# Four value tiles moved into another stage as three rounded passes, and index units in other places

## The chip, the cores and the metric

One core of a Trainium2 chip runs the whole program. The metric is the device time of one execution in microseconds (us). The engines are PE (TensorE matmul; PEld is its weight load), DVE (VectorE), ACT (ScalarE), POOL (GpSimd) and SP (SyncE, which issues the DMAs).

## The reference, cut to what matters

The program computes two model blocks in a row. The change touches the first block's projections of the tokens `h` (16 meta tokens and 1024 others, width 1024):

```python
proj = h @ w_in[l]
(q_a, c_kv, q_idx, k_idx, w_idx, gate_a,
 q_h, f_h, i_h, gate_h) = jnp.split(proj, IN_OFFSETS, axis=-1)
a = dsa_attention(q_a..., rms_norm(c_kv, kv_norm_g[l]), q_idx..., k_idx, w_idx, rel_bias, w_uk[l], w_uv[l])
r = hgrn2(q_h, f_h, i_h, lb_all[l])
```

`c_kv` is the latent (128 wide), `w_idx` four more columns, `q_idx` and `k_idx` the index queries and keys (from which the 256 best keys of each query are found), `i_h` the values of the recurrence (512 wide), `q_h`, `f_h` and `gate_h` its queries, forget gates and output gates (512 each). Only the block's rows behind the meta tokens are returned.

## The kernel before, in words

The kernel is a list of stages with a barrier of all engines behind each, so a stage lasts until its last engine and its last DMA are done. Every engine has its own instruction stream, written out by hand in `nc.Block()`; it is executed in order, and semaphores (`wait_ge`, `then_inc`) join the streams. All tiles lie at fixed places of one arena. The change touches the first stage and the third.

**Stage 1, `stage_spectra_tokens`** (0 to 326 us). Its main loop runs over eight sequences k = 0 to 7 of a Fourier transform of filters. In each, PE makes filter products (`hidden_out`, L883 and L884, four quarters for the next sequence), DVE multiplies them by a decay (L707) and folds them (`fold_even`, L425 to L436; `fold_odd`, L448 to L460), PE multiplies the folds by matrices (`group`, L892, even groups in part 0, odd groups in part 1), ACT copies each group (L812) and SP stores it, 256 KB each (L627). `Y`, which the folds write, has one buffer: `fold_even` of a sequence waits for the even groups of the sequence before, `fold_odd` for its odd groups. Filter products of quarters 0 and 1 stand ahead of a sequence's even groups on PE, those of 2 and 3 ahead of its odd groups; they use two pairs of banks and so wait for L707.

Between these stand units of other work on PE, at places given by tables. `token_products(t)` makes, for one of nine token tiles, the latents (L847, 132 columns, bank 6) and the values (L848, 512 columns, bank 7) in eight steps of 32 bit products. `take_latent` on DVE (L654 to L657) and `copy_values` on ACT (L749) empty the banks, and SP stores the values to DRAM (`vN`). `AT_START` and `AT_MIDDLE` say in which sequence and part each t stands. `index_product(u)` (L861, u = 0 to 5, eight 512 column products each) stands at start and middle of sequences 6 and 7, and two of them (`INDEX_END`) behind the last group.

**Stage 2, `stage_index_scores`** (326.8 to 356 us) is not changed.

**Stage 3, `stage_features`** (356 to 528 us). Two things run side by side:

- DVE searches thresholds with `select_top_keys`: 31 counting passes, four blocks each on DVE (L1082), while ACT counts two more blocks in each pass (`count_pass`, L1152). A pass starts with the candidates of DVE (L1111, L1112) and ends with DVE reading ACT's counts (L1116, L1117).
- PE makes twelve feature tiles m (queries 0 to 3, forget gates 4 to 7, output gates 8 to 11), each a meta unit (L1252, 16 columns, 32 bit) and two units of 512 tokens. These use weights and tokens split into a rounded part and a rest, three products each (`split_product`, L313 to L315). Weights come with `WeightStream`: loaded by SP, rounded by ACT (`W.round`, L2003), their rest made by POOL (`W.rest`, L2009). ACT takes tile m (`take(m)`, L1276) behind counting pass 3m and rounds the weights of m + 2 there. Two sets of three banks alternate. At the stage's start DVE and POOL make the rest of the tokens (L1218).

## Time and profile before

| | us |
|---|---|
| median of 3 runs | 2781.78 (2776.38 to 2785.12) |
| the profiled execution | 2778.38 |
| its span in the profile | 2776.6 |

| engine | busy us | share |
|---|---|---|
| PE | 2532.0 | 91% |
| DVE | 1896.1 | 68% |
| ACT | 1004.1 | 36% |
| POOL | 919.4 | 33% |

The profile is one execution as recorded by the hardware profiler. A share over the whole span is an average over stages with different limits; for a change in two stages, their own stretches and timelines are read. A PE record is longer than the time between two starts, since matmuls are pipelined; costs are read from one start to the next. A 32 bit product is recorded as two instructions.

### The profile page before, as it was taken

To read this page: it belongs to the slowest core of one execution; us is meant where nothing else is said; L and a number is where in the kernel's file an instruction comes from. 1 tells how busy PE (TensorE), PEld (TensorE's weight loads), DVE (VectorE), ACT (ScalarE), POOL (GpSimd) and SP (SyncE) were. 2 spreads that over 40 slices of the span, in tenths; PEclk is the share of its full clock that TensorE was granted. 3 is DMA by queue.
4 is the path that set the end of the run, shared out by engine and by line. 5 is a ranking of instruction groups with operands and counts; after the bars stand their busy time and mean duration, and the time that the engine had idled before them with its cause. 6 is when DMAs were issued, how large, how long until landed. Compare 5 with 4: busy or idle time off the path is not lost. (4 is left out here: it accounts for less than half of the span.)

```text
span 2776.6 us, 30856 instructions
## 1 busy us (share of the span) xinstructions
PE 2532.0 (91%) x11245; PEld 1843.3 (66%) x11245; DVE 1896.1 (68%) x3035; ACT 1004.1 (36%) x1839; POOL 919.4 (33%) x664
## 2 busy tenths in 40 slices
PE   6999989987999998899999999989999997887777
PEld 3444468885565776677878999977788883333365
DVE  7788399987885576478307777756754416999744
ACT  2121447314443434454345555544322220111132
POOL 0000032462331675856322212146422222221244
PEclk9999999998999998999999999999999998999978
DMA  6122201300011332367463222134211124111053
GB/s 201 68 84 84 85 32 39 128 2 8 31 61 77 117 101 90 133 234 252 143 231 84 60 66 61 48 107 160 91 54 46 46 76 169 58 49 34 31 197 106
DMA packets 100936, 259.84 MB, mean 94 GB/s; under 512 B 9410, under 2 KB 28876, under 8 KB 96306
## 3 DMA queue, kind: packets, MB, share of 16 engines
q1 hardware_dynamic: 100786, 257.86, 27.4%
q8 instruction: 91, 1.49, 0.2%
q14 instruction: 59, 0.48, 0.1%
HBM read 199.05 MB, written 58.78 MB: 93 GB/s over the span
## 5 line engine op out<-in xcount | busy, mean ns | idle before, releaser
L313 PE MATMUL psum<-part,part 128*128 128x512 f32 (+1 forms) x2176 | 841.9, 387 | 40.2 <-POOL part L2009 20.3
L2009 POOL TENSOR_TENSOR part<-arena,part 128x512 fp32r<-128x512 f32 (+1 forms) x322 | 456.4, 1427 | 1121.1 <-ACT part L2003 1120.6
L314 PE MATMUL psum<-part,part 128*128 128x512 f32 (+1 forms) x2176 | 818.7, 376 | 0.0
L315 PE MATMUL psum<-part,part 128*128 128x512 f32 (+1 forms) x2176 | 816.6, 375 | 0.0
L313 PEld LDWEIGHTS psum<-part,part 128*128 128x128 f32 x2176 | 415.2, 191 | 133.3 <-POOL part L2009 33.2
L315 PEld LDWEIGHTS psum<-part,part 128*128 128x128 f32 x2176 | 414.8, 191 | 80.5
L314 PEld LDWEIGHTS psum<-part,part 128*128 128x128 f32 x2176 | 415.6, 191 | 78.5 <-issue 2.9
L2003 ACT ACTIVATE part<-arena 128x512 fp32r<-128x512 f32 (+1 forms) x322 | 195.9, 621 | 327.4 <-PE psum L315 254.2
L2849 DVE TENSOR_REDUCE arena<-psum 128x1 f32<-128x1280 f32 x64 | 95.4, 1491 | 102.4 <-PE psum L2801 102.4
L3334 PE MATMUL psum<-arena 128*128 128x512 f32 x320 | 144.9, 616 | 18.9 <-DVE arena L3377 18.9
L3322 PE MATMUL psum<-arena 128*128 128x512 f32 x256 | 121.6, 635 | 35.3 <-DMA arena<-in_dft_fwd 13.4
L2898 ACT ACTIVATE part<-psum 128x512 fp32r<-128x512 f32 (+1 forms) x192 | 93.5, 522 | 144.6 <-PE psum L2810 144.6
L3349 ACT ACTIVATE arena<-psum 128x512 f32<-128x512 f32 x64 | 35.0, 604 | 285.4 <-DVE arena L3406 135.3
L2862 DVE TENSOR_TENSOR part<-psum,part 128x512 fp32r<-128x512 f32 (+1 forms) x192 | 109.1, 596 | 37.9 <-ACT part L2898 37.9
L3334 PEld LDWEIGHTS psum<-arena 128*128 128x128 f32 x320 | 63.0, 198 | 100.6 <-issue 98.6
L892 PE MATMUL psum<-arena 128*128 128x512 f32 x272 | 121.4, 599 | 2.9 <-DVEq L430 2.0
L3322 PEld LDWEIGHTS psum<-arena 128*128 128x128 f32 x256 | 51.4, 205 | 104.9 <-issue 87.3
L3482 POOL TENSOR_TENSOR arena<-arena 128x512 f32<-128x512 f32 x32 | 44.8, 1400 | 225.6 <-DVE arena L3377 225.6
L1916 POOL TENSOR_TENSOR arena<-arena 128x256 f32<-128x256 f32 x56 | 76.9, 1373 | 127.7 <-DVE arena L1934 115.5
L3137 DVE TENSOR_SCALAR arena<-arena 128x511 f32<-128x511 f32 (+1 forms) x48 | 29.9, 623 | 121.0 <-ACT arena L3116 120.9
L1082 DVE TENSOR_SCALAR_CACHE_REDUCE arena<-arena 128x384 bf16<-128x384 f32 (+4 forms) x136 | 103.4, 817 | 0.0
L2810 PE MATMUL psum<-arena 128*128 128x128 f32 x640 | 91.0, 273 | 5.2 <-DVE part L2862 2.7
(361 smaller groups left out, 4234.0 us busy)
## 6 DMA issues: line engine op xcount, KB each, us to landing
arena<-in_ada_w SPq DMA_DIRECT2D x24, 1024.0 KB, 5.7
arena<-in_w_hy SPq DMA_DIRECT2D x40, 512.0 KB, 3.5
scratch_spec<-arena SPq DMA_DIRECT2D x68, 256.0 KB, 2.0
arena<-scratch_spec SPq DMA_DIRECT2D x12, 1024.0 KB, 5.3
arena<-in_w_gate SPq DMA_DIRECT2D x16, 512.0 KB, 3.3
arena<-in_w_out SPq DMA_DIRECT2D x16, 512.0 KB, 3.3
arena<-in_w_mgate SPq DMA_DIRECT2D x16, 512.0 KB, 4.0
arena<-in_w_mout SPq DMA_DIRECT2D x16, 512.0 KB, 4.1
```

The lines of the kernel that those rows point to most:

```text
L313: nc.tensor.matmul(acc, a_hi, b_hi, start=start, stop=False)
L314: nc.tensor.matmul(acc, a_hi, b_lo, start=False, stop=False)
L315: return nc.tensor.matmul(acc, a_lo, b_hi, start=False, stop=stop)
L892: last = mm(K.bank(4 + n % 2), mats[:, m * P:(m + 1) * P], Y[:, y, :], start=(q == 0), stop=(q == 1))
L1082: last = v.tensor_scalar(acts.junk_dve[:, blocks[n]], x[:, blocks[n]], against if isinstance(against, float) else against[:, n:n + 1], 0.0 ...
L2003: self.K.nc.scalar.activation(self.hi[i % 2][:, c], self.raw[i % 2][:, c], ACT.Copy).then_inc(self.rounded, 1)
L2009: self.K.nc.gpsimd.tensor_tensor(self.lo[s][:, c], self.raw[s][:, c], self.hi[s][:, c].bitcast(F32), ALU.subtract).then_inc(self.split, 1)
L2849: v.reduce_max(top[:, i % 2:i % 2 + 1], K.psum[:, at:at + LC], AX_X).then_inc(topped, 1)
L2862: v.tensor_tensor(pT_lo[g % 2][:, k0:k0 + cnt, cols], chunk_bank(n, cnt).rearrange("p (k n) -> p k n", n=P), pT_hi[g % 2][:, k0:k0 + cnt, ...
L2898: a(pT_hi[g % 2][:, k0:k0 + cnt, cols], chunk_bank(n, cnt).rearrange("p (k n) -> p k n", n=P), ACT.Copy)\
L3322: last = nc.tensor.matmul(K.bank(4 * (g % 2) + b), fwd[:, m * P:(m + 1) * P], tile(it, PAIRS[n], part), start=(part == 0), stop=(part == 1))
L3334: last = nc.tensor.matmul(K.bank(u % 8), inv[:, m * P:(m + 1) * P], tile(it, r, part), start=(q == 0), stop=(q == len(blocks) - 1))
```

## The change

- In stage 1 the values of token tiles 5 to 8 are no longer made; their latents are. Tiles 5 to 8 and the six index units stand in other places: tiles 6, 7 and 8 at the middle of sequence 3 and the start and middle of 4; index units at start and middle of sequences 5, 6 and 7, none behind the last group.
- In stage 3 the values of these four tiles are made as split products behind feature tile 3 (`late_products`, 4 tiles x 8 steps x 3 products), in banks 2, 5, 6 and 7. Their weights (2 MB) are loaded at the stage's start, rounded by ACT behind passes 1, 2, 4 and 5, and their rest is made by POOL. ACT copies the four results behind passes 14 and 15, and SP stores them.
- Meta units are left for the forget gates alone (m = 4 to 7). Nothing reads the meta columns of the other eight.
- ACT takes tiles 0 to 7 behind passes 0, 3, 6, 9, 18, 21, 25 and 28, and tiles 8 to 11 behind all passes. The bias product (L1242) stands ahead of tile 5.

```diff
@@ stage_spectra_tokens
-    AT_START = {1: 3, 2: 4, 3: 5, 4: 6, 5: 7}
-    AT_MIDDLE = {0: 2, 5: 8}
-    INDEX_START, INDEX_MIDDLE, INDEX_END = {6: [0], 7: [2]}, {6: [1], 7: [3]}, [4, 5]
+    AT_START = {1: 3, 2: 4, 3: 5, 4: 7}
+    AT_MIDDLE = {0: 2, 3: 6, 4: 8}
+    INDEX_START, INDEX_MIDDLE = {5: 0, 6: 2, 7: 4}, {5: 1, 6: 3, 7: 5}
...
+                early = t < EARLY_VALUES
                 if t:
                     pe.wait_ge(c_ev, t)
-                    pe.wait_ge(i_ev, t)
+                    if early:
+                        pe.wait_ge(i_ev, t)
...
-                    last_i = mm(K.bank(7)[0:n, :], hT[:, k, at:at + n], wi_tiles[k], start=(k == 0), stop=(k == 7))
+                    if early:
+                        last_i = mm(K.bank(7)[0:n, :], hT[:, k, at:at + n], wi_tiles[k], start=(k == 0), stop=(k == 7))
...
-            for u in INDEX_END:
-                index_product(u)
+EARLY_VALUES = 5
...
@@ stage_features
-    UNITS = [(m, j) for m in range(12) for j in (2, 0, 1)]
+    with_meta = lambda m: 4 <= m < 8
+    UNITS = [(m, j) for m in range(12) for j in ((2, 0, 1) if with_meta(m) else (0, 1))]
...
+    LATE = range(EARLY_VALUES, 9)
+    LATE_BANKS = (2, 5, 6, 7)
...
+    TAKEN_AT = {0: 0, 3: 1, 6: 2, 9: 3, 18: 4, 21: 5, 25: 6, 28: 7}
...
+            sp.dma_start(values_raw, dram["w_i"]).then_inc(wv_in, 16)
...
             for m in range(2, 12):
-                sp.wait_ge(products, 3 * (m - 2) + 1)
+                if with_meta(m - 2):
+                    sp.wait_ge(products, unit_at[m - 2, 2] + 1)
                 W.load(sp, m)
+                if m == 6:
+                    for i, t in enumerate(LATE):
+                        sp.wait_ge(late_ev, i + 1)
+                        sp.dma_start(dram["vN"][:, t, :], late_values[:, i, :]).then_inc(late_out, 16)
...
+            def late_products():
+                for k in range(8):
+                    pe.wait_ge(wv_split, k + 1)
+                    for i, t in enumerate(LATE):
+                        at = P * (t - 1)
+                        last = split_product(nc, K.bank(LATE_BANKS[i]), h_hi[k][:, at:at + P],
+                                             h_lo[:, k, META + at:META + at + P], values_hi[k], values_lo[k],
+                                             start=(k == 0), stop=(k == 7))
...
             for u, (m, j) in enumerate(UNITS):
+                if u == unit_at[4, 2]:
+                    late_products()
...
+                if (m, j) == (4, 2):
+                    pe.wait_ge(late_ev, 1)
+                if (m, j) == (5, 2):
+                    pe.wait_ge(late_ev, 3)
...
             for i in range(31):
                 acts.count_pass(act, i)
-                if i % 3 == 0:
-                    take(i // 3)
+                if i in TAKEN_AT:
+                    take(TAKEN_AT[i])
+                if i in (1, 2, 4, 5):
+                    if i == 1:
+                        act.wait_ge(wv_in, 16)
+                    for k in {1: (0, 1), 2: (2, 3), 4: (4, 5), 5: (6, 7)}[i]:
+                        nc.scalar.activation(values_hi[k], values_raw[:, k, :], ACT.Copy).then_inc(wv_rounded, 1)
+                if i in (14, 15):
+                    for n in {14: (0, 1), 15: (2, 3)}[i]:
+                        act.wait_ge(late_mm, 4)
+                        nc.scalar.activation(late_values[:, n, :], K.bank(LATE_BANKS[n]), ACT.Copy).then_inc(late_ev, 1)
...
-            take(11)
+            for m in range(8, 12):
+                take(m)
...
+                for k in {2: range(4), 3: range(4, 8)}.get(m, []):
+                    pool.wait_ge(wv_rounded, k + 1)
+                    nc.gpsimd.tensor_tensor(values_lo[k], values_raw[:, k, :], values_hi[k].bitcast(F32), ALU.subtract)\
+                        .then_inc(wv_split, 1)
```

## Rows read from the trace of the kernel before

**Rows 1.** The page, part 1: busy time of the engines.

```profile
PE 2532.0 (91%) x11245; PEld 1843.3 (66%) x11245; DVE 1896.1 (68%) x3035; ACT 1004.1 (36%) x1839; POOL 919.4 (33%) x664
```

**Rows 2.** By stretch: us; PE, PEld, DVE, ACT, POOL busy (x); PEclk; DMA, GB/s.

```profile
153.60:204.00 50.40, 47.96 (x149) 25.18 (x148) 42.32 (x49) 14.22 (x24) 0.00 (x0) 1.00 0.23 87
...
311.30:326.80 15.50, 13.91 (x33) 5.89 (x31) 0.00 (x0) 1.79 (x3) 0.00 (x0) 1.00 0.09 33
...
388.00:446.30 58.30, 56.11 (x275) 46.46 (x276) 52.14 (x164) 45.78 (x82) 14.25 (x10) 0.97 0.11 37
446.30:528.90 82.60, 77.23 (x368) 63.74 (x367) 78.61 (x235) 50.69 (x100) 17.51 (x14) 0.98 0.08 26
```

**Rows 3.** Timeline of PE, stage 1: start, us, line, tiles, count, idle before.

```profile
146.76 7.03 PE L892 MATMUL psum<-arena 128*128 128x512 f32 x16
153.62 0.39 PE L847 MATMUL psum<-arena 128*128 128x132 f32 x2
153.85 1.02 PE L848 MATMUL psum<-arena 128*128 128x512 f32 x2
154.71 0.39 PE L847 MATMUL psum<-arena 128*128 128x132 f32 x2
...
204.00 7.03 PE L892 MATMUL psum<-arena 128*128 128x512 f32 x16
...
245.60 7.03 PE L861 MATMUL psum<-arena 128*128 128x512 f32 x16
252.07 0.79 PE L883 MATMUL psum<-part,part 128*128 128x512 f32 x1
```

**Rows 4.** Timeline of DVE in stage 1.

```profile
140.53 1.22 DVE L460 SCALAR_TENSOR_TENSOR arena<-arena 128x1024 f32<-128x1024 f32 x1
...
161.63 0.16 DVE L654 TENSOR_SCALAR arena<-psum 128x4 f32<-128x4 f32 x1 [4.02 <-PE psum L847]
...
171.12 1.22 DVE L460 SCALAR_TENSOR_TENSOR arena<-arena 128x1024 f32<-128x1024 f32 x1
...
190.88 0.16 DVE L654 TENSOR_SCALAR arena<-psum 128x4 f32<-128x4 f32 x1 [2.13 <-PE psum L847]
...
199.11 1.23 DVE L460 SCALAR_TENSOR_TENSOR arena<-arena 128x1024 f32<-128x1024 f32 x1
```

**Rows 5.** The page, part 6: DMA issues, count, KB each, us to landing.

```profile
scratch_spec<-arena SPq DMA_DIRECT2D x68, 256.0 KB, 2.0
```

**Rows 6.** Timeline of PE in stage 3.

```profile
374.24 1.85 PE L1252 MATMUL psum<-arena 128*128 128x16 f32 x16
375.94 0.48 PE L313 MATMUL psum<-part,part 128*128 128x512 f32 x1
...
389.21 1.96 PE L1252 MATMUL psum<-arena 128*128 128x16 f32 x16 [1.90 <-ACT arena L1276]
392.14 0.54 PE L313 MATMUL psum<-part,part 128*128 128x512 f32 x1 [0.98 <-POOL part L2009]
...
395.87 0.40 PE L313 MATMUL psum<-part,part 128*128 128x512 f32 x1
...
431.48 1.85 PE L1252 MATMUL psum<-arena 128*128 128x16 f32 x16
...
444.39 1.85 PE L1252 MATMUL psum<-arena 128*128 128x16 f32 x16
```

**Rows 7.** Timeline of ACT in stage 3: the end of pass 14, and the last copy.

```profile
448.35 0.19 ACT L1152 ACTIVATION_READ_ACCUMULATOR arena<-arena 128x1 f32 x1
...
525.19 0.60 ACT L1276 ACTIVATE arena<-psum 128x512 f32<-128x512 f32 x1 [4.92 <-PE psum L315]
```

**Rows 8.** Timeline of DVE: the close of pass 13, and the next stage's start.

```profile
445.46 0.17 DVE L1116 TENSOR_TENSOR arena<-arena 128x6 f32<-128x6 f32 x1 [1.41 <-ACT arena L1152]
...
528.89 5.77 DVE L1396 TENSOR_SCALAR arena<-arena 128x2048 f32<-128x2048 f32 x2 [1.06 <-PEq L100]
```

**Rows 9.** Line 1218: duration ns min/median/max, first and last start, forms.

```profile
L1218 DVE TENSOR_TENSOR part<-arena,part x10: 687/1768/1779, 356.5 to 369.5; 128x512 fp32r<-128x512 f32 x10
L1218 POOL TENSOR_TENSOR part<-arena,part x6: 1728/1736/1743, 360.6 to 369.0; 128x512 fp32r<-128x512 f32 x6
```

More of the change, by code:

```diff
@@ L534, in stage_spectra_tokens @@
               for part, groups in enumerate((EVEN_PART[s], ODD_PART[s])) for p, comp in groups]
-    AT_START = {1: 3, 2: 4, 3: 5, 4: 6, 5: 7}
-    AT_MIDDLE = {0: 2, 5: 8}
-    INDEX_START, INDEX_MIDDLE, INDEX_END = {6: [0], 7: [2]}, {6: [1], 7: [3]}, [4, 5]
-    VALUES_STORED = {r: [t for t in range(9) if t % 2 == r] for r in range(2)}
+    AT_START = {1: 3, 2: 4, 3: 5, 4: 7}
+    AT_MIDDLE = {0: 2, 3: 6, 4: 8}
+    INDEX_START, INDEX_MIDDLE = {5: 0, 6: 2, 7: 4}, {5: 1, 6: 3, 7: 5}
     CHUNKS = [(0, 272), (272, 656), (656, E)]
@@ L613, in _ @@
                         store_values(AT_MIDDLE[k])
-                    if part and k == 5:
-                        sp.wait_ge(i_mm, 9)
+                    if part and k == 3:
+                        sp.wait_ge(i_mm, EARLY_VALUES)
                         load_index(0)
@@ L630, in _ @@
             for r in range(2):
-                sp.wait_ge(v_out[r], 16 * len(range(r, 9, 2)))
+                sp.wait_ge(v_out[r], 16 * len(range(r, EARLY_VALUES, 2)))
             sp.wait_ge(latents_out, 16 * 3)
@@ L774, in copy_index @@
                 act.wait_ge(idx_mm, u + 1)
-                if u == 0:
-                    for r in range(2):
-                        act.wait_ge(v_out[r], 16 * len(VALUES_STORED[r]))
                 a(K.qk_idx[:, u // 2, (u % 2) * HALF:(u % 2 + 1) * HALF], K.bank(6 + u % 2), ACT.Copy).then_inc(idx_ev, 1)
@@ L794, in _ @@
                     a(rstd[0:META, 0:1], rstd[0:META, 0:1], ACT.Sqrt).then_inc(root, 1)
-                for u in INDEX_START.get(k, []):
-                    copy_index(u)
+                if k in INDEX_START:
+                    copy_index(INDEX_START[k])
                 for part in range(2):
@@ L799, in _ @@
                         copy_values(AT_MIDDLE[k])
-                    for u in INDEX_MIDDLE.get(k, []) if part else []:
-                        copy_index(u)
+                    if part and k in INDEX_MIDDLE:
+                        copy_index(INDEX_MIDDLE[k])
                     if part and k == 7:
@@ L857, in index_product @@
                 else:
-                    pe.wait_ge(i_ev if u else c_ev, 9)
+                    pe.wait_ge(*((i_ev, EARLY_VALUES) if u else (c_ev, 9)))
                 pe.wait_ge(idx_in[m % 2], 16 * (m // 2 + 1))
@@ L907, in _ @@
                     token_products(AT_START[k])
-                for u in INDEX_START.get(k, []):
-                    index_product(u)
+                if k in INDEX_START:
+                    index_product(INDEX_START[k])
                 if k < 7:
@@ L923, in _ @@
                     turn_latents()
-                for u in INDEX_MIDDLE.get(k, []):
-                    index_product(u)
+                if k in INDEX_MIDDLE:
+                    index_product(INDEX_MIDDLE[k])
                 for n, p, comp in groups_of(k, 1):
                     group(k, n, p, comp)
-            for u in INDEX_END:
-                index_product(u)
+EARLY_VALUES = 5
 HT = 1024
@@ L1201, in stage_features @@
     SPAN = [(META, HALF), (META + HALF, HALF)]
-    UNITS = [(m, j) for m in range(12) for j in (2, 0, 1)]
+    with_meta = lambda m: 4 <= m < 8
+    UNITS = [(m, j) for m in range(12) for j in ((2, 0, 1) if with_meta(m) else (0, 1))]
+    unit_at = {unit: u for u, unit in enumerate(UNITS)}
+    through = lambda m: unit_at[m, 1] + 1
     S = K.sem
@@ L1206, in stage_features @@
     W = WeightStream(K, "features", [(dram["w_f"][m, :, :], D) for m in range(12)],
-                     [[(products, 3 * m + 3)] * 2 for m in range(12)], (29648, 30672), (48880, 49904), (50928, 51952),
+                     [[(products, through(m))] * 2 for m in range(12)], (29648, 30672), (48880, 49904), (50928, 51952),
                      early=2)
@@ L1214, in stage_features @@
     bias_out = S("bias_in_dram")
+    values_hi = [K.split_view(FEAT + 4 * E + HALF * k, HALF) for k in range(8)]
+    values_lo = [K.split_view(FEAT + 4 * E + 8 * HALF + HALF * k, HALF) for k in range(8)]
+    values_raw = K.view(FEAT + 4 * E + 8 * HALF, 8 * HALF).rearrange("p (k n) -> p k n", k=8)
+    late_values = K.view(FEAT + 4 * E + 12 * HALF, 4 * HALF).rearrange("p (t n) -> p t n", t=4)
+    LATE = range(EARLY_VALUES, 9)
+    LATE_BANKS = (2, 5, 6, 7)
+    wv_in, wv_rounded, wv_split = S("value_weights_loaded"), S("value_weights_rounded"), S("value_weights_split")
+    late_mm, late_ev, late_out = S("late_value_products"), S("late_values_copied"), S("late_values_stored")
+    TAKEN_AT = {0: 0, 3: 1, 6: 2, 9: 3, 18: 4, 21: 5, 25: 6, 28: 7}
     def rest_of_h(eng, ops, k, j, sem):
@@ L1243, in _ @@
                                      stop=True).then_inc(bias_mm, 1)
-                if m >= 2:
-                    pe.wait_ge(emptied, u - 5)
-                    if j == 2:
-                        pe.wait_ge(W.loaded[m % 2], 16 * (m // 2))
+                if (m - 2, j) in unit_at:
+                    pe.wait_ge(emptied, unit_at[m - 2, j] + 1)
+                if j == 2:
+                    pe.wait_ge(W.loaded[m % 2], 16 * (m // 2))
                 if j == 0:
@@ L1272, in take @@
             def take(m):
-                for q, j in enumerate((2, 0, 1)):
+                for j in (2, 0, 1) if with_meta(m) else (0, 1):
                     n, at = (META, L) if j == 2 else (HALF, j * HALF)
-                    act.wait_ge(products, 3 * m + q + 1)
+                    act.wait_ge(products, unit_at[m, j] + 1)
                     nc.scalar.activation(K.feat[:, m, at:at + n], K.bank(3 * (m % 2) + j, n), FUNC[m]).then_inc(emptied, 1)
```

18 lines of the change are left out of this document (12 added, 6 removed).

## Prediction

> **What bounds the kernel now.** The page first: TensorE (PE) is busy 91% of the span and VectorE (DVE) 68% [rows 1], but the change touches two stages only, so the reading is by stage. The table by stretch shows PE almost solid in the spectra stage, and in its last 15.5 us alone, while DVE has nothing left to do; in the features stage PE and DVE are both near full [rows 2]. The timelines say who is last. The spectra stage runs on PE from sequence 5 on; in sequences 2 to 4 a chain on DVE is nearly as long. In the features stage the last product ends at 525.2 and its copy at 525.8, while DVE ends its search at 527.8 and the next stage starts DVE work at 528.89, 1.06 us later [rows 7, 8]. So DVE closes the features stage and PE has about 2 us of slack in it. What leaves the spectra stage is gain as far as DVE lets it be; what enters the features stage costs nearly in full.
>
> **Spectra stage, what goes.** Within a token tile, the 132 column products start 1.09 us apart, the 512 column one 0.23 us after its partner [rows 3]: so 0.23 us for a latent product and 0.86 for a value product. Four tiles (t = 5 to 8) drop 4 x 8 x 0.86 = 27.4 us on PE; a tile of latents alone is 8 x 0.23 = 1.8 us. That such products alone keep this rate no row shows; the 16 column products of the features stage, weight load and all, take 0.21 [rows 6], and at 0.39, the length of one record, the four tiles would take 5.2 us more, mostly under the DVE chain below. I take 1.8. The four evictions on ScalarE (ACT) and their 256 KB stores hang on no one.
>
> How much of 27.4 arrives? Walk from 153.62, the end of sequence 2's odd groups. Before, DVE waited 4.02 us for tile 5's latents [rows 4]; now they are there at 155.4, so sequence 3's last fold ends at 168.4 instead of 172.34. PE is idle by then (latents 1.8, half of the next filter products 1.8, even groups 6.9, latents 1.8: 166.0), and its next filter products wait for DVE's. In sequence 2 the same situation took 5.0 us from the end of L460 (141.75) to the odd groups at 146.76 [rows 3, 4]; so 173.4. The next DVE round took 28.0 us (L460 of sequence 3 to that of 4), 2.1 of it waiting for latents [rows 4]; take off 2.1, add 0.7 for one more latent taken there and 1.3 for filter products that now come after a DVE wait: 27.9, ending at 196.3. PE's odd groups of sequence 4 start at 201.3, against 204.00 before [rows 3]: of the two value tiles dropped by then (13.7 us) 2.7 arrive. From there PE is bound by its own work: odd groups 6.9, index unit and filter half 8.7, even groups 6.9 (223.8), a short wait for DVE's product (sequence 5's last fold ends at 222.8) to 226.3, index unit 6.9, odd groups 6.9, then 61.6 us of units as before (index units 2 to 5 of 6.9, groups, filter products 3.9, transposes 1.1): 301.6, where before PE ended at 325.1. The index units are only moved, 6.5 us from one's start to the next filter product [rows 3] and 6.9 before work of the same type. They need latents (taken by 203.5) and, from the third on, the copy two back, which precedes by several us. Moving them fills sequences 5 to 7 and removes the lone pair at the end. But that pair covered something: the last spectrum tile now is copied (0.6 us) and stored (2.0 us to land [rows 5]) with nothing beside it, and SyncE waits for that. Before, the seam was one copy. So the next stage starts 23.5 - 2.0 = **21.5 us earlier**. Bounds: 18 if PE's clock, which falls when it idles in sequences 3 and 4, also slows a run of groups and latents run slow; 25.4 (27.4 - 2.0) if DVE never held PE.
>
> **Features stage, PE.** Split products start 0.23 us apart, a unit of 24 takes 5.55, so 11.1 per weight tile m; the meta unit takes 1.70, and one m with it 12.9 [rows 6]. The change adds 4 value tiles of 24: 22.2 us, and drops eight meta units, 13.6 us. If that were all, +8.6. Three things make it more:
> - Meta units of m = 0, 1, 2 and 3. That of 0 stood before the first weights were split, and those of 1 and 2 before m = 2's weights, which come from ACT and GpSimd (POOL) after counting pass 0 (PE waits at 389.21 and 392.14 [rows 6]). Dropping them makes PE wait longer, to 392.0 again. Only m = 3's is won here.
> - The gate. m = 2 runs from 392.0 to 405.4 (with its nine slow products), m = 3 to 416.5; weights are ready both times. The value products run 416.5 to 438.7; their weights (2 MB loaded at the stage's start, rounded after passes 1, 2, 4, 5, split by POOL by about 420, eight 1.7 us pieces [rows 9]) are in time, as k = 7 is wanted at 436. Then unit (4, 2) wants bank 2, which ACT copies only after pass 14, and PE takes units in order. Pass 14 ended on ACT at 448.5 [rows 7].
> - ACT takes m = 8 to 11 only after pass 30; two banks per tile and weights rounded there, ready by 521 for m = 10: PE is later than that, so this costs nothing unless PE is early.
>
> When does pass 14 end now? DVE and ACT pace the passes. Added: 1.15 us of rounding after pass 4, where DVE already waited for ACT. Removed: the 1.41 us that DVE waited in pass 13 for ACT (table load and take at pass 12) [rows 8]; it goes to pass 18. Collisions: DVE's pieces of L1218 took 1.77 us beside POOL and 0.69 alone [rows 9]; eight more POOL pieces fall into passes 1 to 5 and DVE makes four tiny operations per pass. None hit: 0. Each holds DVE by 0.85: 6.8. I take 2, because a piece of 1.7 us meets a 0.8 us group in a 3.7 us pass about every other time and for half its length. So 448.5 + 1.7, plus a copy 0.6: 450.8, PE idle for 12 us. The clock is then low: after the 3 us gap before m = 2 the products up to 395.87 came 0.43 apart [rows 6], 1.9 us lost; the same here.
>
> From 450.8: m = 4 in 2.0 + 11.1 + 1.8 = 14.9 (465.7), m = 5 with the bias product 13.3 (479.0), m = 6 and 7 25.8 (504.7), m = 8 to 11 44.4 (549.1), copy 0.6. Weights for these are rounded at passes 18, 21, 25 and 28 (before, near 467, 479, 495, 507) and split 3 to 5 us later, in time each. SyncE's load of m = 6 now stands ahead of the four value stores, and m = 7's behind them (about 460), wanted at 482: covered. DVE ends near 529, no longer last. Next stage at 549.7 + 1.06 = 550.7 instead of 528.89: **21.8 us longer**. Bounds: 18 (no collisions, no clock loss), 27 (every collision). The idle 12 us is the item: without it the stage would grow by 10.
>
> **Sum.** -21.5 + 21.8 = +0.3. Profiled execution: 2778.38 with a span of 2776.6, becoming 2778.7; the median of the runs shown, 2781.78, is 3.4 above it, so I forecast 2782. The stages between and behind are unchanged.
>
> A rule speaks to the collision term: the Trainium skill, "GPSIMD Engine Reference", section 1 (Specifications), says GpSimd shares its SBUF interfaces with VectorE and contends with instructions that have two SBUF inputs or a 2-port mode. By that rule only some tiny operations and the fold of the low halves would be held, the counting passes not; the trace agrees so far (L1218, two inputs, 1.77 against 0.69 us). It would put the term nearer to 2 than 6.8.
>
> **Rivals.**
> - *The gate is shorter than I read, or DVE does not hold PE in sequences 3 and 4 (faster).* If PE arrived at (4, 2) just as the banks are free and lost nothing else, features would cost 10 and the total be 2771; if all 27.4 of spectra arrived, 2778. For it: the products are ready at 438.7. Against: the copies stand behind pass 14 in ACT's order, and passes are paced by DVE. 15%.
> - *Collisions hold DVE and so the gate (slower).* POOL's eight pieces delay each pass they touch; everything after pass 14 moves with it one to one: 6.8 in place of 2 gives +4.8; with spectra at its low end of 18, +8.3: 2790. It decides once pass 14 ends after about 453. For it: 1.77 against 0.69 us [rows 9]. Against: the counting itself is not slowed in the trace. 17%.
> - *The value products aren't ready by pass 14 (the change doesn't do what it says).* If the split weights came late, ACT would wait inside the passes and DVE with it; it needs 12 us of delay against 438.7. Each further us costs one. 3%, within the slower ones.
>
> **How the numbers follow.** A measurement of this kernel can tell 0.3%, 8.3 us. The balanced case, 68%, spans -25.4 + 18 = -7.4 to -20 + 27 = +7, that is 2774 to 2789: all within 0.3%. The range takes in the two rivals' near halves: 2770 to 2791. Faster 0.15, same 0.68, slower 0.17.
>
> **What would show it.** Right: the index-scores stage starts near 305.3; no index product stands behind the last groups; PE idles about 12 us before the first 16 column product of m = 4, which starts near 451; the last split product of features ends near 549 and DVE is done 20 us earlier. Wrong: DVE still folding at 290 in the spectra stage, ACT waiting for value products inside the passes, or DVE closing the features stage.

## The result, and the profile after

| | before | after |
|---|---|---|
| median of 8 runs, us | 2782.00 (2776.38 to 2785.12) | 2793.49 (2790.28 to 2798.39) |
| the profiled execution | 2778.38 | 2794.81 |
| its span | 2776.6 | 2793.0 |

The ratio after to before is 1.0042, 95% interval 1.0031 to 1.0054: the change makes the kernel slower by 0.42%, 11.5 us. The forecast was 2782 and its range ended at 2791. The page's busy times hardly move; the row answers to [rows 1]:

```profile
PE 2524.5 (90%) x11149; PEld 1843.8 (66%) x11149; DVE 1907.6 (68%) x3035; ACT 1008.2 (36%) x1839; POOL 918.7 (33%) x672
```

Where the two traces part, by the starts of the stages:

| | before | after | after - before |
|---|---|---|---|
| stage 2 (index scores) starts | 326.9 | 305.6 | -21.2 |
| stage 3 (features) starts | 356.5 | 334.4 | -22.1 |
| stage 4 (`stage_hgrn`) starts | 528.9 | 533.5 | +4.6 |
| stage 5's first product | 656.0 | 670.0 | +14.0 |

So the shift is -22.1 us in front of stage 3 (-21.2 in stage 1, -0.8 in stage 2, which is unchanged), +26.7 in stage 3, and +9.4 in stage 4, which the change doesn't touch. Behind it the two traces differ by 2 or 3 us more, in a stretch of the attention where this execution of after had a lower granted clock (0.87 in its first 100 us, before 0.92); no run singles that out.

**Stage 1** is as forecast to 0.3 us. The timeline of after: start in us, us of the record, engine, line, operation, tiles, shape, count, and in brackets the idle time before it with what ended it (as in [rows 3]).

```profile
200.84 1.61 PE L894 MATMUL psum<-arena 128*128 128x512 f32 x3
...
294.55 7.03 PE L894 MATMUL psum<-arena 128*128 128x512 f32 x16
...
305.64 1.67 PE L999 MATMUL psum<-arena 64*128 64x384 f32 x8 [4.06 <-PEq L100]
```

Sequence 4's odd groups start at 200.84 (forecast 201.3), the last group ends at 301.6 (301.6), the next stage's PE work begins at 305.6 (305.3). No index product stands behind the last group.

**Stage 3** by stretch: us; PE, PEld, DVE, ACT, POOL busy (x); PEclk; DMA, GB/s, as in [rows 2]. Then the timeline of PE and of ACT around the gate, and the last copy (before: [rows 6, 7]).

```profile
416.00:428.50 12.50, 3.33 (x15) 2.39 (x13) 11.77 (x41) 7.08 (x13) 0.00 (x0) 0.78 0.00 1
428.50:445.00 16.50, 13.98 (x51) 11.86 (x52) 15.95 (x45) 8.45 (x16) 0.00 (x0) 0.65 0.29 95
445.00:531.90 86.90, 86.90 (x401) 70.82 (x399) 63.68 (x191) 47.40 (x89) 20.46 (x16) 1.00 0.10 31
```

```profile
370.01 0.76 PE L313 MATMUL psum<-part,part 128*128 128x512 f32 x1 [6.61 <-POOL part L2059]
...
430.39 1.06 ACT L1328 ACTIVATE arena<-psum 128x512 f32<-128x512 f32 x2
...
431.02 3.60 PE L1288 MATMUL psum<-arena 128*128 128x16 f32 x16 [11.68 <-ACT arena L1328]
434.45 0.77 PE L313 MATMUL psum<-part,part 128*128 128x512 f32 x1
435.02 0.63 PE L314 MATMUL psum<-part,part 128*128 128x512 f32 x1
...
532.05 0.60 ACT L1312 ACTIVATE arena<-psum 128x512 f32<-128x512 f32 x1 [4.93 <-PE psum L315]
```

The gate is there. PE waits 11.68 us for the late copies behind pass 14 (forecast 12), the meta unit that follows takes 3.6 us instead of 1.85, and 13 split products come 0.43 us apart instead of 0.23, at a granted clock of 0.65 over that stretch. Behind 445 PE has no gap in 86.9 us, and DVE has been done for 21 us when the next stage starts.

**Stage 4** is where the forecast had nothing. Its first rows on DVE, POOL and PE in after (before: [rows 8] for DVE, the rest below):

```profile
533.51 7.50 DVE L1446 TENSOR_SCALAR arena<-arena 128x2048 f32<-128x2048 f32 x2 [21.02 <-PEq L100]
...
533.50 6.43 POOL L1517 TENSOR_TENSOR arena<-arena 128x2048 f32<-128x2048 f32 x2 [18.59 <-POOLq L100]
...
538.24 3.14 PE L1564 MATMUL psum<-arena 128*128 128x128 f32 x13 [6.23 <-DVE arena L1446]
```

The same rows of the kernel before:

```profile
529.21 4.36 POOL L1467 TENSOR_TENSOR arena<-arena 128x2048 f32<-128x2048 f32 x1 [18.58 <-POOLq L100]
...
530.17 2.08 PE L1514 MATMUL psum<-arena 128*128 128x128 f32 x8 [5.01 <-DVE arena L1396]
```

Before, DVE started its two key pieces 0.32 us ahead of POOL, the first took 1.23 us, and PE began 1.28 us into the stage. After, POOL is 0.01 us ahead, DVE's first piece takes 4.67 us, and PE begins after 4.7. Then comes the level loop: seven levels of eight chunks, for each of which PE makes scores, DVE copies them by mask (L1414, after: L1464) and multiplies the queries (L1417, L1467), and POOL multiplies the keys (L1476, L1526). From the stage's start to the last masked copy it takes 69.2 us before and 75.5 after: 6.3 of the stage's 9.4 us. The other 3.1 lie behind the loop, where no run separates a cause; that part takes 57.6 to 61.3 us in the traces of all the kernels here, and doesn't follow the length of the loop. A stretch of the loop before, and one after:

```profile
571.28 6.64 POOL L1476 TENSOR_TENSOR arena<-arena 128x256 f32<-128x256 f32 x7
...
572.22 0.47 DVE L1417 TENSOR_TENSOR arena<-arena 128x256 f32<-128x256 f32 x1
572.54 0.79 DVE L1414 COPY_PREDICATED arena<-arena,psum 128x512 f32<-128x512 int32 x1
573.16 0.48 DVE L1417 TENSOR_TENSOR arena<-arena 128x256 f32<-128x256 f32 x1
573.49 0.80 DVE L1414 COPY_PREDICATED arena<-arena,psum 128x512 f32<-128x512 int32 x1
```

```profile
580.94 6.30 POOL L1526 TENSOR_TENSOR arena<-arena 128x256 f32<-128x256 f32 x9
581.18 0.72 DVE L1464 COPY_PREDICATED arena<-arena,psum 128x512 f32<-128x512 int32 x1
581.80 0.85 DVE L1467 TENSOR_TENSOR arena<-arena 128x256 f32<-128x256 f32 x1
582.57 0.72 DVE L1464 COPY_PREDICATED arena<-arena,psum 128x512 f32<-128x512 int32 x1
583.19 0.84 DVE L1467 TENSOR_TENSOR arena<-arena 128x256 f32<-128x256 f32 x1
```

Read the spacing of the masked copies. Before it is 0.95 us, with one piece of POOL (6.64 / 7 = 0.95) in each. After it is 1.38, with two of POOL (0.70 each), and DVE's product takes 0.84 instead of 0.47. The same program runs in two interleavings, that is, orders in which the pieces of the two engines follow each other. I call a spacing of 1.1 us or more slow: of the 55 spacings of the loop one is slow before and 14 are after, 10 of them one behind the other. A single one of 1.18 or 1.19 us, among the first nine, stands in every kernel; it is the one of before.

### The profile page after: what moved, and what is told of

The parts are those of the page before. It is cut to its first block and busy times, and to the rows that moved or that the text cites. A ratio compares the mean times of both kernels' runs of the same rounds, so it can differ in the third digit from the quotient of the medians.

```text
span 2793.0 us, 30654 instructions
## 1 busy us (share of the span) xinstructions
PE 2524.5 (90%) x11149; PEld 1843.8 (66%) x11149; DVE 1907.6 (68%) x3035; ACT 1008.2 (36%) x1839; POOL 918.7 (33%) x672
## 5 line engine op out<-in xcount | busy, mean ns | idle before, releaser
L313 PE MATMUL psum<-part,part 128*128 128x512 f32 (+1 forms) x2208 | 854.9, 387 | 57.3 <-POOL part L2059 35.5
L314 PE MATMUL psum<-part,part 128*128 128x512 f32 (+1 forms) x2208 | 831.3, 376 | 0.0
L315 PE MATMUL psum<-part,part 128*128 128x512 f32 (+1 forms) x2208 | 829.6, 376 | 0.0
L313 PEld LDWEIGHTS psum<-part,part 128*128 128x128 f32 x2208 | 421.3, 191 | 154.2 <-POOL part L2059 42.2
L315 PEld LDWEIGHTS psum<-part,part 128*128 128x128 f32 x2208 | 420.9, 191 | 82.1
L314 PEld LDWEIGHTS psum<-part,part 128*128 128x128 f32 x2208 | 421.9, 191 | 80.2 <-issue 3.0
L1966 POOL TENSOR_TENSOR arena<-arena 128x256 f32<-128x256 f32 x56 | 76.9, 1373 | 130.8 <-DVE arena L1984 115.4
```

The costliest lines, as they stand in the source:

```text
L313: nc.tensor.matmul(acc, a_hi, b_hi, start=start, stop=False)
L314: nc.tensor.matmul(acc, a_hi, b_lo, start=False, stop=False)
L315: return nc.tensor.matmul(acc, a_lo, b_hi, start=False, stop=stop)
```

## The experiments

All times are medians, and each ratio is against runs of the kernel before made beside them (its medians: 2781.2 to 2784.4). "Loop" is from stage 4's start to the start of the last masked copy.

### The two stages apart

e3 has stage 1 of the change and stage 3 of before, so that the values of token tiles 5 to 8 are made nowhere; e4 has stage 1 of before and stage 3 of the change. In the code one function of the one kernel stands in the other:

```diff
 e3: the kernel before, in stage_spectra_tokens
-    AT_START = {1: 3, 2: 4, 3: 5, 4: 6, 5: 7}
-    AT_MIDDLE = {0: 2, 5: 8}
+    AT_START = {1: 3, 2: 4, 3: 5, 4: 7}
+    AT_MIDDLE = {0: 2, 3: 6, 4: 8}
...
+                    if early:
+                        last_i = mm(K.bank(7)[0:n, :], hT[:, k, at:at + n], wi_tiles[k], start=(k == 0), stop=(k == 7))
```

> Stage 1 as changed, stage 3 as before. The values of token tiles 5 to 8 aren't computed anywhere (older tiles are stored in their place), so the time is read without them. By my sums stage 2 starts 21 us earlier than before, stage 3 is closed by VectorE again, and the stages behind are as before: 2782 - 21.5 = 2760.5. Rival: the stages behind are longer whenever what precedes them shifts, whoever closes stage 3: 2765 to 2773.

> Stage 1 as before (all values there), stage 3 as changed (values of tiles 5 to 8 made a second time). Stage 3 took 199.0 us in the changed kernel against 172.4: +26.7. If only that counts, 2782 + 26.7 = 2808.7. If the new stage 3 also brings the longer recurrence stage with it (Theory A), 2814 to 2820.

e3: 2760.34 us, ratio 0.9912 (0.9897 to 0.9927); stage 2 starts at 305.6, stage 4 at 507.0, 21.9 early, and its loop takes 69.2 as before. e4: 2814.83, ratio 1.0112 (1.0098 to 1.0126); by its trace stage 3 is 26.0 us longer than before (198.4), and stage 4 another 9.0 (136.1), with a loop of 75.2. So stage 1 gives its 21 us (with stage 2 behind it 22), and stage 3's new form costs more than itself. The long loop comes with the new stage 3 and not with the new stage 1.

### The gate in stage 3

```diff
-    TAKEN_AT = {0: 0, 3: 1, 6: 2, 9: 3, 18: 4, 21: 5, 25: 6, 28: 7}
+    TAKEN_AT = {0: 0, 3: 1, 6: 2, 9: 3, 16: 4, 19: 5, 22: 6, 26: 7, 29: 8}
...
-                    for n in {14: (0, 1), 15: (2, 3)}[i]:
+                    for n in {12: (0, 1), 13: (2, 3)}[i]:
```

> The changed kernel with ScalarE copying the four late value tiles behind counting passes 12 and 13 instead of 14 and 15, and taking tiles 4 to 8 behind passes 16, 19, 22, 26 and 29. If the gate is what makes stage 3 long, PE's idle time before the meta unit of m = 4 falls from 11.7 to about 4 us, stage 3 ends 9 us earlier and the kernel takes about 2784.5. Rival: the weights of m = 6 to 11 become late instead (rounded behind passes), and it wins under 3 us.

2783.20 us, ratio 1.0001 (0.9993 to 1.0010). PE's first meta unit:

```profile
422.04 3.60 PE L1288 MATMUL psum<-arena 128*128 128x16 f32 x16 [4.15 <-ACT arena L1328]
```

The wait is 4.15 us instead of 11.68 and stage 3 takes 191.8 us instead of 199.1. The gate's place, and not PE's own work, set its length; 7.3 us of it come back at once by copying two passes earlier. Its loop in stage 4 is still 74.8.

The other part of the change's stage 3, meta units for gates alone, put into the kernel before:

```diff
-    UNITS = [(m, j) for m in range(12) for j in (2, 0, 1)]
+    with_meta = lambda m: 4 <= m < 8
+    UNITS = [(m, j) for m in range(12) for j in ((2, 0, 1) if with_meta(m) else (0, 1))]
```

> The kernel before with one part of the change alone: the products with the meta features (16 columns) are made for the forget gates only (4 of 12 groups), without the late values. It takes 8 times 16 short products from TensorE and 8 copies from ScalarE in stage 3. Theory A (stage 3 of the kernel before ends by VectorE's passes of the search, with TensorE ahead of need): stage 3 at 172 to 173 us, VectorE still closes it, stage 4 unchanged, 2780 to 2784 us. Theory B (TensorE sets the end with it): 8 units of about 0.9 us less, 2775 to 2777. Theory C (the shorter stage 3 alone is enough to put GpSimd's pieces out of step in the level loop): loop 73 to 75 us and 2786 to 2790.

2781.20 us, ratio 0.9993 (0.9983 to 1.0003), stage 3 172.2 us, loop 69.2: it gives nothing by itself, since DVE closes that stage.

### Stage 4: its head

POOL opens the stage with `total(2)`, a product of neighbouring pairs of 128x2048 elements, and then makes smaller totals and its pieces of the levels. e1 lets `total(2)` wait for DVE's first key piece in the changed kernel. e7 does it on top of e2. e5 lets DVE close stage 3 in the changed kernel, e6 lets ACT close it in the kernel before. e8 puts a short POOL piece first, on top of e2.

```diff
 e1, e7
+            pool.wait_ge(keys_made, 1)
             total(2)
 e5 (end of DVE's stage 3)
+            dve.wait_ge(emptied, len(UNITS))
+            link(nc.vector.tensor_copy(K.threshold, K.threshold))
 e6 (end of ACT's stage 3)
+            act.wait_ge(searched, 1)
+            nc.scalar.activation(acts.junk_act[:, 0:HALF], acts.key[:, 0:HALF], ACT.Copy)
 e8 (moved here from behind the totals)
+            link(g.tensor_scalar(k_meta, f[:, :, L:E], -1.0, 1.0, ALU.mult, ALU.add))
             total(2)
```

> The changed kernel, but in the recurrence stage (the one behind features) GpSimd waits for the first of VectorE's two key pieces before its own first piece. Changed kernel: 2793.5 us; its stage 3 gave back what stage 1 won and 4.6 us more, and the stages behind it were 12 us longer in the profile. Theory A (the order of two engines): after the new stage 3 GpSimd starts 0.01 us before VectorE, VectorE's first piece takes 4.67 us instead of 1.14, PE starts 3.7 us later and the pieces of both engines meet more often behind it. Then this kernel wins 4 to 10 us: 2784 to 2790, the first product of that stage about 1.3 us behind its start, VectorE's first piece 1.1 us. Theory B (the granted clock alone): the loss is slow stretches of TensorE that fall elsewhere; then it stays within 2 us of 2793.

> The changed kernel, but in stage 3 VectorE waits for ScalarE's last copy and rewrites six columns, so that VectorE is again the last engine at the stage's barrier. In the runs so far GpSimd started its first piece of the recurrence stage with or before VectorE (4.67 us for VectorE's first piece) in the three kernels whose stage 3 is closed by ScalarE, and 0.3 to 0.4 us behind it (1.1 to 1.2 us for the piece) in the two where VectorE closes it. If who closes the stage decides the order, that piece takes 1.2 us here, the recurrence stage is 8 us shorter and the kernel takes about 2786 (0.5 us for the wait included). If the order comes from something else in the new stage 3, it stays at 2793 to 2794.

> The kernel before, but in stage 3 ScalarE waits for VectorE's search and makes one more copy of 512 columns, so that ScalarE is the last engine at the barrier. Its own price is about 0.8 us. If who closes the stage decides, VectorE's first piece behind it takes 4.67 us and the recurrence stage grows by 8: 2782.5 + 0.8 + 8 = 2791. If not, 2783 to 2784.

> Both edits on the changed kernel: late value tiles copied behind passes 12 and 13 (alone: 2783.2), and GpSimd's first piece of the recurrence stage behind VectorE's first (alone: 2784.6, 9 less than the changed kernel). If the two losses are separate, they add: 2774 to 2775. If the shift in time alone moves the rest again, 2778 to 2783.

> As the one before, but GpSimd doesn't wait: its 128x64 meta key piece (0.5 us), which the kernel makes later in the stage, stands ahead of its first large piece. GpSimd's large piece then starts some 0.5 us behind VectorE's start, as in the kernel before. If that order is what counts, VectorE's first piece takes 1.2 to 1.7 us and the recurrence stage 127 to 128 us in place of 136: 2775. If the short piece holds VectorE as well, the piece takes over 4 us and the time stays at 2783.

| | time | ratio to before | PE begins after | loop | slow spacings of 55 |
|---|---|---|---|---|---|
| before | | | 1.3 | 69.2 | 1 |
| e3 | 2760.34 | 0.9912 | 1.3 | 69.2 | 1 |
| after | 2793.49 | 1.0042 | 4.7 | 75.5 | 14 |
| e1 | 2784.55 | 1.0009 (0.9996 to 1.0021) | 1.3 | 72.1 | 9 |
| e5 | 2795.14 | 1.0035 (1.0022 to 1.0049) | 4.7 | 75.4 | 14 |
| e6 | 2784.75 | 1.0001 (0.9992 to 1.0010) | 1.3 | 73.1 | 11 |
| e2 | 2783.20 | 1.0001 | 4.7 | 74.8 | 12 |
| e7 | 2781.34 | 0.9988 (0.9979 to 0.9997) | 1.3 | 75.0 | 17 |
| e8 | 2785.50 | 1.0003 (0.9994 to 1.0012) | 1.3 | 76.7 | 21 |

e5 says that it doesn't matter who closes stage 3: POOL is still first. e1 gained 9 us and seemed to settle the matter with the head. But e7, which separate gains would have brought to 2774, has the head of before as well and a loop of 75.0; e8, at 2775 if the order in the head counted, has that head and 76.7; and e6, with the head and the stages of before, has 73.1. So a late head is not needed for a long loop; the loop goes with the number of slow spacings, and e1 got fewer of them.

### Stage 4: the loop

The first idea was to keep the two engines together, one piece each: POOL's piece of a chunk waits for DVE's product of the chunk before. In e9 on the changed kernel, e10 on e7, e11 on the kernel before.

```diff
                     pool.wait_ge(products, 8 * li + c + 1)
+                    pool.wait_ge(grown, 8 * li + c)
```

> The changed kernel with one wait more in stage_hgrn: for piece c of chunk li, GpSimd's addition in the level loop waits until VectorE has done 8*li+c pieces of its own (grown >= 8*li+c), so that GpSimd can't run ahead of VectorE by more than the piece. Theory A (the level loop is longer because GpSimd's pieces of 128x512 run out of step with VectorE's: after the change 0.82 us each beside VectorE's 0.51, and 75.5 us for the loop; before 0.98, 0.47 and 69.2 us): with the pieces held in step the loop takes 69 to 71 us though stage 3 is the new one, the head of the stage stays at 4.7 us, and the time is 2785 to 2788. Theory B (the order of the two engines is a sign and not the cause; the loop is long because it begins later against a transfer or another engine): the loop stays at 75 us and the time at 2793 to 2795. Theory C (GpSimd's slack is needed; each added wait puts its own latency into the loop): 77 us or more, 2797.

> The changed kernel with three edits: the copies of the late values behind passes 12 and 13, GpSimd's sum of the stage's head behind VectorE's first key piece, and the pacing of GpSimd's pieces of the level loop by VectorE's. With the first two alone the kernel took 2781.3 and its level loop 75.0 us. Theory A (the two engines' order is the cause of the long loop): loop 69 to 71 us, 2775 to 2777 us, faster than both kernels by 0.2% or more. Theory B: loop 75 us and 2781. Theory C (pacing costs by itself): 2784 or more.

> The kernel before with the pacing of GpSimd's pieces of the level loop by VectorE's alone. It is the control for the two kernels above: the pacing should change nothing where the pieces are in step already. Theory A: loop 69 to 70 us, 2781 to 2784, ratio 1.000 within 0.001. Theory B, the same. Theory C (the wait costs by itself): loop 71 us or more, 2785 or more.

All three missed. e9: 2796.01 us, ratio 1.0042 (1.0031 to 1.0054), loop 78.7. e10: 2784.34, 1.0003 (0.9994 to 1.0013), loop 76.9. e11: 2789.44, 1.0024 (1.0015 to 1.0033), loop 77.5. The control shows why: in e11 the first eight spacings, where the wait binds, are 1.27 us instead of 0.99; from the 24th on come seven of 0.98 to 2.03, where POOL is behind, isn't bound and catches up; and from there to the end they are 1.05 instead of 0.95. Keeping step was not enough. In the kernel before POOL enters level m = 4 three pieces behind DVE, after its small totals (at 564.81, as DVE makes its 20th product of the levels and POOL its 17th piece), and stays there; in the changed kernel it enters four behind, beside the 21st product, and catches up. So e13 (on the changed kernel) and e14 (on e7) hold a lag of four, by DVE's masked copies (the expectation of e13 takes it for the lag of the kernel before, which is three):

```diff
                     pool.wait_ge(products, 8 * li + c + 1)
+                    if li >= 3:
+                        pool.wait_ge(taken, min(8 * li + c + 5, 64))
```

e15 and e16 leave POOL's 56 key pieces out of the changed kernel and out of the kernel before:

```diff
-                    g.tensor_tensor(k, k, of_block(m, c, 1), ALU.mult).then_inc(grown_k, 1)
+                    pool.sem_inc(grown_k, 1)
```

> The changed kernel with one wait more in stage_hgrn, of another kind than the pacing: from the level m = 4 on, GpSimd's piece n waits until VectorE has copied the scores of chunk n+4 (taken >= n+5), so that GpSimd keeps the lag of four pieces that it has in the kernel before, and each piece of its starts with VectorE's product, not with VectorE's copy. Theory A (the slow spacings of 1.36 us come where GpSimd catches up, two pieces of 0.70 us in one chunk of VectorE's): no spacing over 1.2 us is left from that level on, the loop takes 71 to 73 us instead of 75.5 (the stage's head stays at 4.7 us), and the time is 2787 to 2790. Theory B (any wait more on GpSimd costs, as the pacing did): the loop stays at 75 us or more, 2793 or more.

> The changed kernel with the late copies behind passes 12 and 13, with GpSimd's first sum of stage_hgrn behind VectorE's first key piece (both together took 2781.3 with a level loop of 75.0 us), and with GpSimd kept four pieces behind VectorE. Theory A: the loop takes 69 to 70 us, as in the kernel before, and the time is 2775 to 2777, under both kernels. Theory B: the loop stays at 75 us, 2781 or more.

> The changed kernel without GpSimd's 56 products of the keys in the level loop (only their signals are given, so the keys of the levels are wrong). Theory A (the nine microseconds are made of GpSimd's access to SBUF beside VectorE's): each chunk of the loop takes 0.94 us, the product of VectorE 0.42 us, the loop 69 to 71 us with the head at 4.7 us, and stage 4 is at most 4 us longer than in the same kernel made from the kernel before. Theory B (something else that came with the new stage 3, a clock or a transfer): the loop stays 6 us longer than that of its sister.

> The kernel before without GpSimd's 56 products of the keys in the level loop (only their signals are given). If the pieces in step with VectorE cost nothing, the loop stays at 68 to 69 us and the time at 2781 to 2784; if they cost 0.03 us a chunk or more, 66 us and 2779. It is the sister of the kernel above: the difference of the two loops is what the head alone costs, 3 us by theory A and 6 us by theory B.

| | time | ratio to before | PE begins after | loop | slow spacings of 55 |
|---|---|---|---|---|---|
| e13 | 2783.93 | 1.0001 (0.9993 to 1.0009) | 4.7 | 71.1 | 3 |
| e14 | 2776.92 | 0.9972 (0.9962 to 0.9982) | 1.3 | 70.6 | 3 |
| e15 | 2784.37 | 1.0004 (0.9994 to 1.0013) | 4.7 | 69.2 | 1 |
| e16 | 2782.55 | 0.9993 (0.9985 to 1.0002) | 1.3 | 68.6 | 1 |

Without POOL's pieces the two loops are 69.2 and 68.6 us and the two stages 129.6 and 129.9: the late head alone costs the loop 0.6 us, not 3.4, and the difference of the two kernels is 1.8 us instead of 11.5. With the pieces held behind, the changed kernel takes 2783.93 instead of 2793.49 (expected 2787 to 2790): by the traces 4.4 us of it in the loop, 3.0 behind the loop in stage 4, and the rest in the stages after. A stretch of e13:

```profile
583.58 0.41 DVE L1467 TENSOR_TENSOR arena<-arena 128x256 f32<-128x256 f32 x1
583.83 0.66 POOL L1528 TENSOR_TENSOR arena<-arena 128x256 f32<-128x256 f32 x1 [0.29 <-DVE arena L1464]
583.91 0.73 DVE L1464 COPY_PREDICATED arena<-arena,psum 128x512 f32<-128x512 int32 x1
584.53 0.40 DVE L1467 TENSOR_TENSOR arena<-arena 128x256 f32<-128x256 f32 x1
```

POOL's piece is released by the end of DVE's masked copy before it (L1464), starts 0.25 us into DVE's product, and has ended (584.49) when the next product begins (584.53). It takes 0.66 us and the product 0.40 or 0.41: neither holds the other for long, and the spacing is 0.95 us, as in e15 without any piece of POOL. A wait for the product, as in e9, comes 0.3 us later and lets the piece reach into the next product. Which of the two counts in e13, the lag or this phase, no run separates.

### What starts the slow spacings

The traces answer this in part. PE's first product of level m = 8 needs POOL's first piece of m = 4, its 17th. In each kernel with key pieces PE stands idle in front of that product (before: 3.21 us, until 565.80, which is 0.14 us behind the piece's end). In 13 of these 18 kernels some 16 of the next records come 0.21 us apart instead of 0.11; the granted clock there is 0.51 before, 0.52 after and 0.50 in e2, which is the lower of its two levels, 1.2 GHz. In the kernel before DVE still has finished scores to copy meanwhile. Where POOL is a piece or more later it runs out of them, and its masked copy waits for PE. PE's row of the kernel before, and DVE's rows in e2:

```profile
565.80 0.46 PE L1514 MATMUL psum<-arena 128*128 128x128 f32 x2 [3.21 <-DVE arena L1414]
```

```profile
564.23 0.73 DVE L1464 COPY_PREDICATED arena<-arena,psum 128x512 f32<-128x512 int32 x1
564.85 0.42 DVE L1467 TENSOR_TENSOR arena<-arena 128x256 f32<-128x256 f32 x1
565.80 0.73 DVE L1464 COPY_PREDICATED arena<-arena,psum 128x512 f32<-128x512 int32 x1 [0.54 <-PE psum L1564]
566.43 0.90 DVE L1467 TENSOR_TENSOR arena<-arena 128x256 f32<-128x256 f32 x1
```

(The profile puts PE's wait down to DVE; DVE's copies were long done, and the piece of POOL was not.) POOL's 17th piece stands beside DVE's 19th product in e1, e3, e6, e7 and e8, the 20th in before and e12, the 21st in after, e4 and e5, the 22nd in e2, and the 23rd in the paced e9 to e11. In none of the first seven does a copy wait for PE; in the other seven one does, by 0.07 us in after to 1.6 us in e9, and POOL catches up at that very place, from the 24th or 25th spacing on. So in the changed kernel the slow spacings begin at a wait for PE (no run takes this wait alone away), and the late head goes with it: all kernels with the late head have POOL in the 21st place or later. In e13, two of the three slow spacings that remain (1.13 and 1.40) are this wait, with DVE's product at 0.40 to 0.42 us and so not held by POOL. But e1, e6, e7 and e8 turn slow without a wait for PE, at the 44th, 39th, 28th and 19th spacing; what starts it there is open.

### Is there a version that beats both?

e14 does, by 0.28% against before. Two more runs tell what it owes to what: e17 has the hold alone in the kernel before, e18 is e14 without the head's wait.

> The kernel before with the hold alone: from level m = 4 on, GpSimd's piece n waits for taken >= n+5. Theory A (the hold gains only where GpSimd would catch up, and in the kernel before one of 55 spacings is over 1.1 us): loop 69 to 70 us, 2781 to 2785, ratio 1.000 within 0.001. Theory B (the hold is worth something by itself): 2779 or less.

> The changed kernel with the late copies behind passes 12 and 13 and the hold, without the wait in the stage's head (e14 without that wait). Without the key pieces the head cost the loop 0.5 us only (69.2 against 68.7). Theory A: loop 70.5 to 71.5 us, 2776 to 2778, as e14. Theory B (the head's late first products count in full beside the pieces): loop 73 us or more, 2780.

e17: 2782.66 us, ratio 1.0001 (0.9993 to 1.0010), loop 69.9. e18: 2776.77, ratio 0.9977 (0.9968 to 0.9985), loop 70.8. The hold gives nothing where POOL doesn't catch up (its lag of four costs two spacings of 1.16 and 1.36 us, by the wait for PE; a lag of three was not run), and the head's wait isn't needed. So the change with its late copies behind passes 12 and 13 and with the hold is faster than the kernel before by 0.23% to 0.28%. It needs both: e13 (hold alone) and e2 (gate alone) are each level with before.

## Why the prediction was wrong, point by point

- **"The stages between and behind are unchanged."** This step failed, and it is the larger part of the miss. Stage 4 is 9.4 us longer, 6.3 of them in its level loop by the interleaving of POOL's and DVE's pieces (e13, e15, e16); of the 3.1 behind the loop the cause stays open. Without the 9.4 us the changed kernel would take 2784; without the features stage's 4.9 below it would take 2788.6, inside the range as well, so it needed both to leave it. The prediction looked at the seams of the stages for who is last, and never at what the next stage does with another arrival. The rows of before held a warning: pieces that take 1.77 us beside POOL and 0.69 alone [rows 9] were used for one term in stage 3, while stage 4 has 56 pieces of POOL beside 56 products of DVE.
- **Spectra stage, -21.5.** Right, with its steps: of 27.4 us that leave PE 21.2 arrive, as DVE's chain in sequences 3 and 4 holds (PE waits 3.9 us for it at 169.87 and 3.0 at 197.47). e3 alone gives 2760.3, and 2782 - 21.5 = 2760.5.
- **Features stage, +21.8.** Mechanism right, size off by 4.9: it is 26.7, at the end of the stated bounds (18 to 27). Two terms were too small. *Pass 14's shift*, forecast 1.7, is 4.0. Walk down the passes of DVE, counted from 0 and each against the stage's start: no shift up to the start of pass 2, +1.0 and +2.1 inside pass 2, +1.05 in each of passes 5 and 6, +0.2 in pass 10, and -1.4 in pass 13 for the removed wait. One of these, the 1.05 of pass 5, is ACT's rounding (forecast 1.15). The rest of the added time is four collisions, each of a DVE operation on 128x2 or 128x6 that POOL's new pieces (L1356) hold:

```profile
371.90 1.18 DVE L1113 TENSOR_SCALAR arena<-arena 128x2 f32<-128x2 f32 x1
...
376.04 1.26 DVE L1117 TENSOR_TENSOR arena<-arena 128x6 f32<-128x6 f32 x1
377.33 1.21 DVE L1118 SCALAR_TENSOR_TENSOR arena<-arena 128x6 f32<-128x6 f32 x1
...
396.89 1.22 DVE L1113 TENSOR_SCALAR arena<-arena 128x2 f32<-128x2 f32 x1
```

  Each takes 1.2 us where the same lines elsewhere take 0.17: 4.2 us in all, in place of the 2 that I took; 4.2 + 1.05 + 0.2 - 1.4 is the 4.0. Half of POOL's eight pieces hit something, as the forecast had it; but each held DVE for 1.0 to 1.1 of its 1.3 us, and not for half of its length. *What follows the gate*, forecast 2.0 for the meta unit and 1.8 for slow products, is 3.4 (431.02 to 434.45) and 13 x 0.20 = 2.6: 6.0 in place of 3.8, since after the longer idle time the meta unit was slow too. These two terms, 2.3 and 2.2, are 4.5 of the 4.9. The rest of the stage is near the forecast: m = 2 starts 35.6 us into it (35.5), and ACT waited for no value tile.
- **A rule weighed.** The Trainium skill, "GPSIMD Engine Reference", section 1 (Specifications), says that GpSimd shares its SBUF interfaces with VectorE, and contends with instructions of two SBUF inputs or in a 2-port mode. I used it to leave the collision term near 2. The trace agrees for the products (two inputs, held) and for the masked copy from PSUM, which stays between 0.71 and 0.80 us in either interleaving. It also shows a TENSOR_SCALAR with one SBUF input held, on 128x2 (L1113 above) as on 128x2048 (L1446). No row tells whether these ran in a 2-port mode, so they don't contradict the rule; what failed is that I counted inputs alone and made the term small, where the tiny operations count in full.
- **The rivals.** *Collisions hold DVE and so the gate* is the one that came nearest: 4.2 us against its 6.8. Its price of 2790 still falls short, since it too lacked stage 4. *Faster* didn't come: PE waited 11.7 us at the gate. *Values not ready by pass 14* didn't come either: ACT didn't wait for them.
- **The bounds.** The balanced case's upper end is added up as -20 + 27 = +7, where the stated bound of the first term is 18: -18 + 27 = +9, that is 2791. That is the end of the range as given, and the time lies above it too.
- **What stays open.** Why POOL begins stage 4 0.3 us earlier after the new stage 3 (in all kernels that have it and an unchanged head, whoever closes the stage); what turns the loop slow in e1, e6, e7 and e8; and the 3.1 us behind the loop. A guess by phase doesn't hold: once in step, POOL's piece starts between 0.02 us behind DVE's product and 0.04 ahead of it in the kernel before, and 0.08 to 0.10 ahead where e1, e6 and e7 turn slow, but in e12 it comes to 0.09 ahead and nothing happens.

## What to carry to other kernels

Where the instructions of two engines hold each other, write their relative order into the program by a wait that keeps a lag, instead of leaving it to when they happen to arrive; an edit in the stage ahead can otherwise cost 9 us in a stage that it never touched. Look also for the third engine that waits for the later of the two, as PE does here. When a step of a sum says "unchanged", look there for pieces of two engines that hold each other, and give the range their price. And where such a wait stands matters: one that released POOL by DVE's masked copy, four behind, in e13 gained 10 us, one that released it by DVE's product in e9 gained nothing.

## What the runs showed of the hardware

- A 128x2048 DVE TENSOR_SCALAR took 1.23 us ahead of a POOL TENSOR_TENSOR of 128x2048, and 4.67 us when POOL's was 0.01 us ahead: DVE's waits for POOL's piece (3.6 to 4.4 us) to end. DVE operations on 128x2, 0.17 us alone, took 1.2 us in the same way.
- The same 56 pieces on each side run at 0.95 us a chunk with one POOL piece in each (POOL's record 0.98 us long, against 0.66 where e13 starts it later), or at 1.38 with two (0.70 each, holding DVE's product to 0.84). The lines of POOL before, after, and in e13, with loops of 69.2, 75.5 and 71.1 us; the mean length of POOL's records (981, 823, 754 ns) does not tell which loop is long:

```profile
L1476 POOL TENSOR_TENSOR arena<-arena 128x256 f32<-128x256 f32 x56 | 52.9, 981 | 5.0 <-PE psum L1514 4.8 <-POOL arena L1489 0.2
```

```profile
L1526 POOL TENSOR_TENSOR arena<-arena 128x256 f32<-128x256 f32 x56 | 44.7, 823 | 12.5 <-PE psum L1564 11.9 <-POOL arena L1539 0.2
```

```profile
L1528 POOL TENSOR_TENSOR arena<-arena 128x256 f32<-128x256 f32 x56 | 41.5, 754 | 20.0 <-PE psum L1566 10.6 <-DVE arena L1464 9.3
```

- After 11.7 us without work and the short products of the meta unit, 13 products of 512 columns ran at 0.43 us (granted clock 0.65 in that stretch) before the spacing was 0.23 again; after the 6.6 us wait at 370.01 they come 0.43 apart as well.
- In the level loop the products of 128 columns behind a wait of 3.2 us came 0.11 us apart at first and then 0.21 for some 16 records, at a granted clock of 0.51, until they were at 0.11 again (the kernel before, 565.80 to 570). After e18's wait of 3.4 us they stayed at 0.11.
